# Routing two token tiles by pairs of heads during the key projection, and building one-hots for four tokens at once

## Chip, cores and metric

One core of a Trainium2 chip runs the whole kernel. The metric is the device time of one execution in microseconds; several executions are timed and their median is given. One more execution was recorded by the hardware profiler.

## What is computed

The reference is one layer of a streaming encoder on 512 tokens of width 1024. Its first sublayer mixes tokens (a combined projection, windowed attention with sinks beside an HGRN2 recurrence, gates, an output projection, LayerNorm). Its second sublayer, which the change touches, is a product-key retrieval of single-neuron experts (PEER):

```python
def block(xt):                                  # 128 tokens
    q = (xt @ wq).reshape(PEER_BLOCK, 8, 2, 128)
    s1 = jnp.einsum('thd,kd->thk', q[:, :, 0], keys[0])
    s2 = jnp.einsum('thd,kd->thk', q[:, :, 1], keys[1])
    v1, i1 = lax.top_k(s1, 16)
    v2, i2 = lax.top_k(s2, 16)
    cand = (v1[..., :, None] + v2[..., None, :]).reshape(PEER_BLOCK, 8, 256)
    sc, ci = lax.top_k(cand, 16)
    e = i1[ci // 16] * 128 + i2[ci % 16]        # take_along_axis
    g = jax.nn.softmax(sc, axis=-1)
    hid = jnp.einsum('thkd,td->thk', u[e], xt)
    out = jnp.einsum('thk,thkd->td', g * gelu(hid), v[e])
```

Each token picks 8 x 16 = 128 of 16384 experts. The layer ends with `x <- LayerNorm(alpha * x + out)`.

## The kernel before

The 512 tokens are four tiles of 128. The first sublayer runs as two "fronts": `front(A)` for tile 0 and `front(B)` for tiles 1 to 3. Each ends with the key projection (w_items of `peer_wq`, one item of 1 MB per head) and, for each head, the scores against the 128 + 128 keys (`key_scores`, copied out by ScalarE at line 969, counted by `ks_out`).

The second sublayer is computed in two ways at once.

**Gathered tiles (0 and 1).** VectorE does the routing (`route`, line 1299), which finds the top 16 by MAX8, FIND_INDEX8 and MATCH_REPLACE8, adds the candidates, takes the top 16 again and turns positions into expert numbers by one-hots of 16. A route has 17 dependent steps (`ROUTE_STEPS`). GpSimd (POOL) then gathers one row of `u` or `v` per token and pick (256 rows of 0.52 MB over the 128 tokens for a tile: 128 of u, 128 of v) into a ring of `SLOTS` = 12 buffers (line 1482), and VectorE consumes each one: a dot product for u (line 1084), a multiply-add into `acc` for v (line 1095). `rows_until(q)` (line 1077) consumes rows until q are done; it is called with hand-set counts between VectorE's other work. Rows 0 to 255 belong to tile 0, 256 to 511 to tile 1.

**Dense tiles (2 and 3).** All 16384 experts are computed for their 256 tokens, in 128 chunks of 128. `hidden(c)` on TensorE (line 784) multiplies a chunk of `u_cols` with the tokens; ScalarE applies gelu into a ring of `AHEAD` = 32 chunks (`act_ring`). The gate weights are expanded to a dense table: for each token a matmul of two one-hot matrices (`spread`, line 804), which VectorE builds in groups of four tokens (`one_hots`, lines 1379 and 1380, two buffers of one group each), and ScalarE copies each group out (`copy_gates`, line 1006). 64 groups make the table; it is stored to DRAM (`gates_d`) and read back in 16 blocks of 8 chunks. `weigh(c)` on VectorE (line 1390) multiplies the chunk's activations by it, `combine(c)` on TensorE (line 814) multiplies by a chunk of `v_cols` into four banks.

TensorE's order after the fronts is fixed: `hidden` 0 to 31, with `picks(0)` (three transposes of tile 2's picks and weights) ahead of chunk `TURN_AT`; then `spread` 0 to 63, with `picks(1)` ahead of group 32; then `combine(c)` and `hidden(c + 32)` in turn, then the last 32 `combine`. `hidden(c)` waits for gelu c - 2 to free its bank.

ScalarE's order: gelu 0 to 31, with `gate_exps(0)` ahead of chunk `EXP_AT`; `gate_exps(1)`; the copies of `spread`; then gelu 32 onward. After gelu `NORM0_W + ACT_LAG` = 23 + 25 = 48 it runs `root(0)`, the square root of the second norm of tile 0.

VectorE's order after `front(B)`: `rows_until(EARLY_ROWS)`; the routing of the dense tiles in halves of four heads (`route_half`, line 1338), with `gate_args` and `gate_weights` (subtract the greatest score; sum, reciprocal, multiply) between; `one_hots(0)`, `one_hots(1)`; then `weigh(c)` for c from 0 to 127, with work tied to chunk numbers: tile 1's two half routings after chunks 15 and 19; at c = `NORM0_W` = 23 `rows_until(256)` and tile 0's second norm; after that `rows_until(rows_at(c))`, where

```python
def rows_at(c):
    return min(4 * NE, 2 * NE + int((c - NORM0_W) * ROWS_PER_CHUNK))
```

SP issues all plain loads in order. After chunk c it loads `u_cols` c + 36, `v_cols` c + 4, and after each eighth chunk a block of gates; four buffers each for u and v. `steps(...)` issues instructions and waits for their completion, `ch.gate()` the same.

Of the kernel before, what the change touches and what calls it, by code (L numbers as in the profile page):

```python
# [12 lines left out]
P = 128  # L13
# [54 lines left out]
QUAD = 4  # L68
QUADS = ND // QUAD
GBLK = 8  # L70
TURN_AT = 22
EXP_AT = 10
FIRST_W = 16
ROUTE1_W = 4
ROWS_PER_CHUNK = 2.5
EARLY_ROWS = 224

# [95 lines left out]
def build(nc, x, xT, w_items, keysT, pos, inv_freq, sinks, lb_logits, norm_g,  # L173
          ln1, ln2, ident_d, causal_d, chunk_d, iota_d, u_rows, v_rows, u_cols, v_cols, gates_d, out):
    with ExitStack() as ctx:
# [9 lines left out]
        def view(kb, *dims, parts=P, dt=F32):  # L185
# [6 lines left out]
            if len(dims) == 1:  # L192
# [23 lines left out]
        g_buf = [view(148 + 8 * k, GROUPS, GBLK, GROUP) for k in range(2)]  # L216
        hot1 = view(164, 2, QUAD, NK)
        hot2 = view(168, 2, QUAD, NK)

# [44 lines left out]
        e12d = [e12, state_in[:, 0:2, :]]  # L264
        idxT = [[chunk_mask[:, j * P:(j + 1) * P] for j in range(3)],
                [state_in[:, 2, :], state_in[:, 3, :], normg[:, :]]]

# [238 lines left out]
        def _(pe):  # L506
# [281 lines left out]
            def picks(d):  # L788

                pe.wait_ge(pick_ready, d + 1)  # L790
                if d:
                    pe.wait_ge(g_out, d * QUADS // len(DENSE))
                flat = gate_w[:, d, :, :].rearrange("p h k -> p (h k)")
                for j, src in enumerate((e12d[d][:, 0, :], e12d[d][:, 1, :], flat)):
                    last = turn(bank[:, 6 + d, j * P:(j + 1) * P], src, ident[:, :])
                last.then_inc(pick_turned, 1)

            def spread(q):

                pe.wait_ge(hot_ready, q + 1)  # L800
                if q >= 2:
                    pe.wait_ge(g_out, q - 1)
                for j in range(QUAD):
                    last = mm(bank[:, 6 + q % 2, j * NK:(j + 1) * NK], hot1[:, q % 2, j, :], hot2[:, q % 2, j, :],  # L804
                              start=True, stop=True)
                last.then_inc(g_done, 1)
# [13 lines left out]
            for c in range(AHEAD):  # L820
                if c == TURN_AT:
                    picks(0)
                hidden(c)
            for q in range(QUADS):
                if q == QUADS // 2:
                    picks(1)
                spread(q)
# [6 lines left out]
        def _(act):  # L834
# [154 lines left out]
            def gate_exps(d):  # L989

                act.wait_ge(gate_arg, d + 1)
                fn(gate_w[:, d, :, :], gate_w[:, d, :, :], ACT.Exp).then_inc(gate_exp, 1)

            def copy_picks(d):

                act.wait_ge(pick_turned, d + 1)
                for j in range(3):
                    fn(idxT[d][j], bank[:, 6 + d, j * P:(j + 1) * P], ACT.Copy).then_inc(pick_out, 1)

# [14 lines left out]
            for c in range(AHEAD):  # L1014
                if c == EXP_AT:
                    gate_exps(0)
                if c == TURN_AT:
                    copy_picks(0)
                gelu(c)
            gate_exps(1)  # L1020
            for q in range(QUADS):
                if q == QUADS // 2:
                    copy_picks(1)
                copy_gates(q)
# [13 lines left out]
        def _(dve):  # L1038
# [298 lines left out]

            def route_half(t, half, e12, store):

                h0 = half * PH // 2  # L1340
                dve.wait_ge(B.ks_out, (h0 + PH // 2 - 1) * B.nt + t - B.t0 + 1)
                dve.sem_inc(route_gate, 1)
                route(range(h0, h0 + PH // 2), lambda b: B.s12[:, t - B.t0, (2 * h0 + b) * NK:(2 * h0 + b + 1) * NK],
                      cand, onehot, e12, store)

# [12 lines left out]

            def gate_args(d):

                v.tensor_tensor(gate_w[:, d, :, :], sco, sco[:, :, 0:1].to_broadcast([P, PH, TOPK]),
                                ALU.subtract).then_inc(gate_arg, 1)
# [7 lines left out]
            def one_hots(d):  # L1370

                dve.wait_ge(pick_out, 3 * (d + 1))
# [74 lines left out]

# [3 lines left out]
            for c in range(EXPERTS):  # L1451
                weigh(c)
                if c == FIRST_W - 1:
                    dve.wait_ge(g_done, QUADS)
                    route_half(GATHERED[1], 0, e12, store1)
                if c == FIRST_W + ROUTE1_W - 1:
                    route_half(GATHERED[1], 1, e12, store1)
                    softmax_arg()
# [90 lines left out]
```

## Time and profile before

| | us |
|---|---|
| median of 3 executions | 1749.85 (1747.1 to 1752.8) |
| profiled execution, device time | 1742.3 |
| its span in the profile | 1740.5 |
| TensorE busy | 1560.2 (90%) |
| VectorE busy | 1147.9 (66%) |
| ScalarE busy | 273.8 (16%) |
| GpSimd busy | 618.8 (36%) |
| mean granted TensorE clock | 0.954 |
| DMA, mean over the span | 296 GB/s |

PE is TensorE's matmuls, PEld its weight loads, DVE VectorE, ACT ScalarE, POOL GpSimd, SPq the queue of the engine that issues loads. A float32 matmul of the program shows as two instructions: 16 make a `hidden`, 8 a `combine`. L804 is line 804 of the kernel. In the views by time, a row gives the start in us, the duration in us, the instructions and, in brackets, the idle time of the engine before it with what released it. The engines work beside each other, so a large busy share alone does not say that an engine sets the time; the idle times and what ended them do.

### The profile page before, as it was taken

The numbers are of one execution on the slowest core, as the hardware profiler recorded it, in microseconds if no ns is written. First come the engines' busy times: TensorE is split into PE (matmuls) and PEld (weight loads), VectorE is DVE, ScalarE is ACT, GpSimd is POOL, SyncE is SP. The second block draws the span as 40 slices with busy tenths as digits, with TensorE's granted clock in tenths as the row PEclk, the third lists the DMA queues.
The fourth block names the chain that finished last, engine by engine and source line by source line (L and its number), as shares of the span: only waits on it lengthen the run. The fifth ranks groups of instructions, "written<-read, shape, count | busy, mean of one in ns | idle before, by whom it ended". The sixth has DMA issues, their size and how long they took to land.

```text
span 1740.5 us, 18273 instructions
## 1 busy us (share of the span) xinstructions
PE 1560.2 (90%) x6542; PEld 1102.0 (63%) x6542; DVE 1147.9 (66%) x2661; ACT 273.8 (16%) x545; POOL 618.8 (36%) x518
## 2 busy tenths in 40 slices
PE   8898998789987999996649996999999999999886
PEld 7798687555565568885536663666666666665332
DVE  1415899886789889979965587434554346545675
ACT  2501114610100112125530010000000000000000
POOL 0002435466764750000000065445553345434540
PEclk9898998879998999999979998999999999999988
DMA  8586877669997994443353589999999999999992
GB/s 304 198 284 247 323 259 261 230 231 397 396 371 307 381 410 164 147 131 145 146 193 136 179 313 409 374 382 404 365 357 347 369 343 371 372 355 355 395 401 97
DMA packets 143209, 515.62 MB, mean 296 GB/s; under 512 B 14608, under 2 KB 33808, under 8 KB 133648
## 3 DMA queue, kind: packets, MB, share of 16 engines
q0 software_dynamic: 74016, 269.52, 40.7%
q1 hardware_dynamic: 69104, 244.94, 37.8%
q8 instruction: 52, 0.85, 0.2%
q14 instruction: 37, 0.30, 0.0%
HBM read 495.53 MB, written 18.87 MB: 296 GB/s over the span
## 4 chain that ended last, share of the span: by engine, by line
PE 57%; DVE 24%; DMA 8%; issue 4%; POOL 3%; ACT 2%; SPq 0%; DVEq 0%; ACTq 0%
PE bank L814 22%; PE bank L784 21%; PE bank L689 6%; DVE arena L1380 4%; DVE arena L1095 3%; POOL arena L1482 3%; DMA arena<-v_d,arena 3%; DVE arena L1379 3%; DMA arena<-v_cols_d 3%; DVE arena L1084 2%; DVE arena L1290 2%; DVE arena L1286 2%; PE bank L699 1%; PE bank L701 1%; DVE arena L1295 1%
## 5 line engine op out<-in xcount | busy, mean ns | idle before, releaser
L1482 POOL DMA_INDIRECT arena<-v_d,arena x256 | 294.0, 1148 | 620.7 <-DVE arena L1095 523.6
L814 PE MATMUL bank<-arena 128*128 128x512 f32 x1024 | 462.9, 600 | 34.8 <-DMA arena<-v_cols_d 34.8
L1482 POOL DMA_INDIRECT arena<-u_d,arena x256 | 323.5, 1264 | 448.9 <-DVE arena L1084 214.3
L784 PE MATMUL bank<-arena 128*128 128x256 f32 x2048 | 460.8, 381 | 19.1 <-ACT arena L987 18.2
L784 PEld LDWEIGHTS bank<-arena 128*128 128x128 f32 x2048 | 390.5, 191 | 114.3 <-issue 64.8
L1095 DVE SCALAR_TENSOR_TENSOR arena<-arena 128x1024 f32<-128x1024 f32 x256 | 328.5, 1283 | 37.7 <-DMA arena<-v_d,arena 17.1
L814 PEld LDWEIGHTS bank<-arena 128*128 128x128 f32 x1024 | 197.0, 193 | 243.4 <-issue 219.2
L1084 DVE CUSTOM_DVE_ANT_0 arena<-arena 128x1024 f32<-128x1024 f32 x256 | 302.6, 1218 | 27.6 <-DMA arena<-u_d,arena 27.2
L1390 DVE TENSOR_TENSOR arena<-arena 128x256 f32<-128x256 f32 x128 | 52.0, 419 | 306.5 <-DMA arena<-gates_d 306.4
L987 ACT ACTIVATE arena<-bank 128x256 f32<-128x256 f32 x128 | 49.0, 385 | 698.3 <-PE bank L784 698.2
L764 PE MATMUL bank<-arena 128*128 128x128 f32 (+1 forms) x512 | 117.6, 391 | 1.4 <-ACT arena L956 1.4
L689 PE MATMUL bank<-arena 128*128 128x128 f32 (+1 forms) x512 | 115.2, 386 | 0.1
L804 PE MATMUL bank<-arena 128*128 128x128 f32 x512 | 76.1, 295 | 41.3 <-DVE arena L1380 40.0
L536 PE MATMUL bank<-arena 128*128 128x256 f32 x448 | 100.8, 388 | 3.5 <-ACT arena L848 3.5
L764 PEld LDWEIGHTS bank<-arena 128*128 128x128 f32 x512 | 80.1, 198 | 35.4 <-ACT arena L956 2.2
L689 PEld LDWEIGHTS bank<-arena 128*128 128x128 f32 x512 | 78.7, 193 | 35.6 <-issue 2.6
L804 PEld LDWEIGHTS bank<-arena 128*128 128x128 f32 x512 | 64.6, 198 | 53.0 <-DVE arena L1380 52.9
L536 PEld LDWEIGHTS bank<-arena 128*128 128x128 f32 x448 | 86.9, 195 | 16.6 <-ACT arena L848 3.9
L1006 ACT ACTIVATE arena<-bank 128x512 f32<-128x512 f32 x64 | 67.4, 1056 | 49.5 <-PE bank L804 49.4
L724 PE MATMUL bank<-arena 128*128 128x256 f32 x256 | 57.9, 388 | 8.6 <-DVE arena L1250 5.9
L524 PE MATMUL bank<-arena 128*128 128x128 f32 (+1 forms) x256 | 58.0, 391 | 7.6 <-DMA arena<-w_items_d 7.6
L1286 DVE MAX8 arena<-arena 128x8 f32<-128x128 f32 (+1 forms) x192 | 51.0, 324 | 14.0 <-ACT arena L969 10.0
(195 smaller groups left out, 1067.5 us busy)
## 6 DMA issues: line engine op xcount, KB each, us to landing
arena<-w_items_d SPq DMA_DIRECT2D x66, 1024.0 KB, 7.2
arena<-u_cols_d SPq DMA_DIRECT2D x128, 512.0 KB, 5.4
arena<-v_cols_d SPq DMA_DIRECT2D x128, 512.0 KB, 8.7
gates_d<-arena SPq DMA_DIRECT2D x8, 2048.0 KB, 6.3
arena<-gates_d SPq DMA_DIRECT2D x16, 1024.0 KB, 11.1
arena<-u_d,arena POOLq DMA_INDIRECT x256, 8.8
arena<-v_d,arena POOLq DMA_INDIRECT x256, 9.7
arena<-ln_d SPq DMA_DIRECT2D x4, 512.0 KB
```

The lines of the kernel that those rows point to most:

```text
L536: last = mm(bank[:, b % 4, 0:TW], F.act_in[:, c, t * P:(t + 1) * P], w[:, c, :], start=c == 0, stop=c == KC - 1)
L689: last = mm(bank[:, b + g, 0:n], w[:, g * KC + c, :], F.act_in[:, c, :], start=c == 0, stop=c == KC - 1)
L764: last = mm(bank[:, b % 4, 0:n], w[:, c, half * P:(half + 1) * P], F.act_in[:, c, :], start=c == 0, stop=c == KC - 1)
L784: last = mm(bank[:, 4 + c % 2, 0:ND], u_buf[:, c % UBUFS, k, :], B.act_in[:, k, B.n - ND:B.n], start=k == 0, stop=k == KC - 1)
L804: last = mm(bank[:, 6 + q % 2, j * NK:(j + 1) * NK], hot1[:, q % 2, j, :], hot2[:, q % 2, j, :], start=True, stop=True)
L814: last = mm(bank[:, 2 * n + half, :], act_ring[c % AHEAD][:, n * P:(n + 1) * P], v_buf[:, c % VBUFS, half * 512:(half + 1) * 512], start=c ...
L1006: fn(stage[g % 2][:, :, k * QUAD:(k + 1) * QUAD].rearrange("p e t -> p t e"), bank[:, 6 + q % 2, :].rearrange("p (t e) -> p t e", t=QUAD), ...
L1084: v.tensor_tensor_reduce(rows[:, s, :], rows[:, s, :], x1[:, t, :], 1.0, 0.0, ALU.mult, ALU.add, hid[:, k:k + 1]).then_inc(row_used, 1)
L1095: v.scalar_tensor_tensor(out=acc[t], in0=rows[:, s, :], scalar=wv[:, k:k + 1], in1=acc[t], op0=ALU.mult, op1=ALU.add).then_inc(row_used, 1)
L1286: ch(v.max(best(b)[:, part], values(b)))
L1380: last = v.tensor_scalar(hot2[:, q % 2, j, :], iota[:, :], i2, g, ALU.is_equal, ALU.mult)
L1482: pool.indirect_dma_start(rows[:, r % SLOTS, :], None, table, bass.IndirectOffsetOnAxis(eidx[:, t, k:k + 1], 0)).then_inc(landed[r % SLOTS ...
```

## The change

The routing of tiles 2 and 3 goes in pairs of heads instead of fours, both tiles in turn, starting after 192 rows instead of 224; a pair waits for the key scores of its own two heads and those before. Both tiles' exponentials (`EXP_AT` 15, was 10) and transposes (`TURN_AT` 18, was 22) stand among the first 32 `hidden` chunks. The one-hots of four tokens come from one comparison over 2 x 4 x 128 elements, waited for, and one multiplication over 4 x 128. The copies of the picks are two per tile instead of three. In the last phase 2.75 rows go with a chunk instead of 2.5. The core of the diff:

```diff
-TURN_AT = 22
-EXP_AT = 10
+TURN_AT = 18
+EXP_AT = 15
+PAIR = 2
-ROWS_PER_CHUNK = 2.5
-EARLY_ROWS = 224
+ROWS_PER_CHUNK = 2.75
+EARLY_ROWS = 192
...
-        hot1 = view(164, 2, QUAD, NK)
-        hot2 = view(168, 2, QUAD, NK)
+        hot = view(164, 2, 2 * QUAD, NK)
...
             for c in range(AHEAD):
                 if c == TURN_AT:
                     picks(0)
+                    picks(1)
                 hidden(c)
+            pe.wait_ge(pick_out, 2 * len(DENSE))
             for q in range(QUADS):
-                if q == QUADS // 2:
-                    picks(1)
                 spread(q)
...
-                act.wait_ge(gate_arg, d + 1)
+                act.wait_ge(gate_arg, len(DENSE) * (PH // PAIR - 1) + d + 1)
...
-                for j in range(3):
-                    fn(idxT[d][j], bank[:, 6 + d, j * P:(j + 1) * P], ACT.Copy).then_inc(pick_out, 1)
+                fn(idxT[d], bank[:, 6 + d, 0:2 * P].rearrange("p (k t) -> p k t", k=2), ACT.Copy).then_inc(pick_out, 1)
+                fn(gT[d], bank[:, 6 + d, 2 * P:3 * P], ACT.Copy).then_inc(pick_out, 1)
...
             for c in range(AHEAD):
                 if c == EXP_AT:
                     gate_exps(0)
+                    gate_exps(1)
                 if c == TURN_AT:
                     copy_picks(0)
+                    copy_picks(1)
                 gelu(c)
-            gate_exps(1)
             for q in range(QUADS):
-                if q == QUADS // 2:
-                    copy_picks(1)
                 copy_gates(q)
...
-            def route_half(t, half, e12, store):
+            def route_part(t, part, parts, e12, store):
-                h0 = half * PH // 2
-                dve.wait_ge(B.ks_out, (h0 + PH // 2 - 1) * B.nt + t - B.t0 + 1)
+                nh = PH // parts
+                h0 = part * nh
+                dve.wait_ge(B.ks_out, (h0 + nh - 1) * B.nt + t - B.t0 + 1)
...
-                    for j in range(QUAD):
-                        t = q * QUAD + j - d * P
-                        i1, i2, g = (x[:, t:t + 1] for x in idxT[d])
-                        v.tensor_scalar(hot1[:, q % 2, j, :], iota[:, :], i1, None, ALU.is_equal)
-                        last = v.tensor_scalar(hot2[:, q % 2, j, :], iota[:, :], i2, g, ALU.is_equal, ALU.mult)
-                    last.then_inc(hot_ready, 1)
+                    ts = slice(q * QUAD - d * P, (q + 1) * QUAD - d * P)
+                    both = [P, 2, QUAD, NK]
+                    out = hot[:, q % 2, :, :].rearrange("p (k j) e -> p k j e", k=2)
+                    steps(lambda: v.tensor_tensor(out, iota[:, :].unsqueeze(1).unsqueeze(1).to_broadcast(both),
+                                                  idxT[d][:, :, ts].unsqueeze(3).to_broadcast(both), ALU.is_equal))
+                    v.tensor_tensor(out[:, 1, :, :], out[:, 1, :, :],
+                                    gT[d][:, ts].unsqueeze(2).to_broadcast([P, QUAD, NK]), ALU.mult).then_inc(hot_ready, 1)
...
-            for half in range(2):
-                route_half(DENSE[0], half, e12d[0], None)
-            gate_args(0)
-            route_half(DENSE[1], 0, e12d[1], None)
-            gate_weights(0)
-            route_half(DENSE[1], 1, e12d[1], None)
-            gate_args(1)
-            one_hots(0)
-            gate_weights(1)
-            one_hots(1)
+            for part in range(PH // PAIR):
+                for d, t in enumerate(DENSE):
+                    route_part(t, part, PH // PAIR, e12d[d], None)
+                    gate_args(d, PAIR * part)
+            for d in range(len(DENSE)):
+                gate_weights(d)
+            for d in range(len(DENSE)):
+                one_hots(d)
```

The two half routings of tile 1 stay halves. `NORM0_W`, `ACT_LAG`, `FIRST_W` and the order of SP and POOL are as before.

## Rows read from the trace of the kernel before

**Rows 1.** The page's part 4: the chain that ended last, by engine.

```profile
PE 57%; DVE 24%; DMA 8%; issue 4%; POOL 3%; ACT 2%; SPq 0%; DVEq 0%; ACTq 0%
```

**Rows 2.** Busy time of each engine by stage, granted clock, DMA share.

```profile
core 0: us, PE busy (x) PEld busy (x) DVE busy (x) ACT busy (x) POOL busy (x), PEclk, DMA share, GB/s
...
773.00:893.00 120.00, 76.41 (x515) 64.44 (x513) 113.25 (x499) 69.82 (x70) 0.00 (x0) 0.97 0.31 128
...
1047.00:1064.00 17.00, 0.21 (x2) 0.11 (x1) 11.13 (x13) 2.10 (x4) 7.38 (x8) 0.64 1.03 409
...
1064.00:1200.00 136.00, 136.00 (x469) 90.78 (x470) 79.33 (x146) 7.36 (x20) 73.84 (x58) 0.98 1.00 389
...
1200.00:1500.00 300.00, 300.00 (x1044) 198.18 (x1044) 136.93 (x216) 17.14 (x45) 125.42 (x103) 1.00 0.95 363
...
1593.00:1740.50 147.50, 115.28 (x258) 50.24 (x256) 96.09 (x108) 2.28 (x5) 51.76 (x46) 0.90 0.78 295
```

**Rows 3.** TensorE in order of time: start, duration, instructions, idle before.

```profile
660.15 41.68 PE L784 MATMUL bank<-arena 128*128 128x256 f32 x192 [0.83 <-DMA arena<-u_cols_d]
...
703.27 34.77 PE L784 MATMUL bank<-arena 128*128 128x256 f32 x160 [1.45 <-ACT arena L987]
...
772.75 1.95 PE L804 MATMUL bank<-arena 128*128 128x128 f32 x16
...
890.78 1.16 PE L804 MATMUL bank<-arena 128*128 128x128 f32 x8 [0.65 <-DVE arena L1380]
...
1063.92 6.09 PE L784 MATMUL bank<-arena 128*128 128x256 f32 x16 [16.79 <-ACT arena L987]
...
1642.67 29.18 PE L814 MATMUL bank<-arena 128*128 128x512 f32 x64 [8.07 <-DMA arena<-v_cols_d]
...
1680.41 44.51 PE L814 MATMUL bank<-arena 128*128 128x512 f32 x96 [8.57 <-DMA arena<-v_cols_d]
```

**Rows 4.** VectorE in order of time, same columns.

```profile
568.93 36.01 DVE L1095 SCALAR_TENSOR_TENSOR arena<-arena 128x1024 f32<-128x1024 f32 x26 [0.47 <-DVE arena L1095]
...
643.68 1.64 DVE L1286 MAX8 arena<-arena 128x8 f32<-128x128 f32 x8
...
645.46 0.09 DVE L1290 MATCH_VALUE_LOAD arena<-arena 128x8 f32 x1
...
672.13 1.64 DVE L1286 MAX8 arena<-arena 128x8 f32<-128x128 f32 x8 [0.18 <-DVE arena L1326]
...
773.84 0.29 DVE L1379 TENSOR_SCALAR arena<-iota,chunk_mask 128x128 f32<-128x128 f32 x1 [10.86 <-PE bank L804]
...
831.84 0.29 DVE L1379 TENSOR_SCALAR arena<-iota,state_in 128x128 f32<-128x128 f32 x1 [2.87 <-ACT normg L998]
...
1007.77 27.68 DVE L1095 SCALAR_TENSOR_TENSOR arena<-arena 128x1024 f32<-128x1024 f32 x20
...
1057.19 2.67 DVE L1095 SCALAR_TENSOR_TENSOR arena<-arena 128x1024 f32<-128x1024 f32 x2 [2.45 <-DMA arena<-v_d,arena]
```

**Rows 5.** ScalarE in order of time, same columns.

```profile
598.82 1.28 ACT L969 ACTIVATE arena<-bank 128x256 f32<-128x256 f32 x3
...
701.12 0.31 ACT L992 ACTIVATE arena<-arena 128x128 f32<-128x128 f32 x1 [4.48 <-DVE arena L1361]
...
891.98 1.03 ACT L1006 ACTIVATE arena<-bank 128x512 f32<-128x512 f32 x1 [0.77 <-PE bank L804]
...
1061.88 0.20 ACT L1012 ACTIVATE rstd<-rstd 128x1 f32<-128x1 f32 x1 [28.61 <-DVE rstd L1272]
```

**Rows 6.** VectorE's groups by shape: busy us, mean ns, idle before.

```profile
L1307 DVE TENSOR_TENSOR arena<-arena 128x1024 f32<-128x1024 f32 x6 | 7.3, 1218 | 0.0
...
L1275 DVE TENSOR_SCALAR arena<-arena,mv,rstd 128x1024 f32<-128x1024 f32 x8 | 6.5, 813 | 0.3
...
L1235 DVE TENSOR_TENSOR arena<-arena,rms 128x512 f32<-128x512 f32 x4 | 2.8, 692 | 0.1
```

**Rows 7.** The second one-hot of a token, line 1380: ns min/median/max.

```profile
L1380 DVE TENSOR_SCALAR arena<-iota,chunk_mask x128: 334/340/354, 759.5 to 827.9; 128x128 f32<-128x128 f32 x128
```

More of the change, by code:

```diff
@@ L264, in build @@
         e12d = [e12, state_in[:, 0:2, :]]
-        idxT = [[chunk_mask[:, j * P:(j + 1) * P] for j in range(3)],
-                [state_in[:, 2, :], state_in[:, 3, :], normg[:, :]]]
+        idxT = [chunk_mask[:, 0:2 * P].rearrange("p (k t) -> p k t", k=2), state_in[:, 2:4, :]]
+        gT = [chunk_mask[:, 2 * P:3 * P], normg[:, :]]
         A = Front("a", 0, 1, 0, sem)
@@ L790, in picks @@
                 pe.wait_ge(pick_ready, d + 1)
-                if d:
-                    pe.wait_ge(g_out, d * QUADS // len(DENSE))
                 flat = gate_w[:, d, :, :].rearrange("p h k -> p (h k)")
@@ L803, in spread @@
                 for j in range(QUAD):
-                    last = mm(bank[:, 6 + q % 2, j * NK:(j + 1) * NK], hot1[:, q % 2, j, :], hot2[:, q % 2, j, :],
+                    last = mm(bank[:, 6 + q % 2, j * NK:(j + 1) * NK], hot[:, q % 2, j, :], hot[:, q % 2, QUAD + j, :],
                               start=True, stop=True)
@@ L1336, in softmax_arg @@
                 v.tensor_tensor(gexp, sco, sco[:, :, 0:1].to_broadcast([P, PH, TOPK]), ALU.subtract).then_inc(gexp_arg, 1)
-            def route_half(t, half, e12, store):
-                h0 = half * PH // 2
-                dve.wait_ge(B.ks_out, (h0 + PH // 2 - 1) * B.nt + t - B.t0 + 1)
+            def route_part(t, part, parts, e12, store):
+                nh = PH // parts
+                h0 = part * nh
+                dve.wait_ge(B.ks_out, (h0 + nh - 1) * B.nt + t - B.t0 + 1)
                 dve.sem_inc(route_gate, 1)
-                route(range(h0, h0 + PH // 2), lambda b: B.s12[:, t - B.t0, (2 * h0 + b) * NK:(2 * h0 + b + 1) * NK],
-                      cand, onehot, e12, store)
+                route(range(h0, h0 + nh), lambda b: B.s12[:, t - B.t0, (2 * h0 + b) * NK:(2 * h0 + b + 1) * NK],
+                      cand[:, 0:nh, :, :], onehot[:, :, 0:nh * TOPK, :], e12, store)
             def weights(t):
@@ L1357, in normalise, with gate_args @@
                 steps(lambda: v.tensor_tensor(g, g, gsum.unsqueeze(2).to_broadcast([P, PH, TOPK]), ALU.mult))
-            def gate_args(d):
-                v.tensor_tensor(gate_w[:, d, :, :], sco, sco[:, :, 0:1].to_broadcast([P, PH, TOPK]),
+            def gate_args(d, h0):
+                hs = slice(h0, h0 + PAIR)
+                v.tensor_tensor(gate_w[:, d, hs, :], sco[:, hs, :], sco[:, hs, 0:1].to_broadcast([P, PAIR, TOPK]),
                                 ALU.subtract).then_inc(gate_arg, 1)
@@ L1370, in one_hots @@
             def one_hots(d):
-                dve.wait_ge(pick_out, 3 * (d + 1))
+                dve.wait_ge(pick_out, 2 * (d + 1))
                 for q in range(d * QUADS // len(DENSE), (d + 1) * QUADS // len(DENSE)):
@@ L1454, in _ @@
                     dve.wait_ge(g_done, QUADS)
-                    route_half(GATHERED[1], 0, e12, store1)
+                    route_part(GATHERED[1], 0, 2, e12, store1)
                 if c == FIRST_W + ROUTE1_W - 1:
-                    route_half(GATHERED[1], 1, e12, store1)
+                    route_part(GATHERED[1], 1, 2, e12, store1)
                     softmax_arg()
```

## The prediction

> **What bounds the kernel now.** I read the page first, then the busy time by stage, then each engine's own order of time, because the page's shares mix stages with different limits. By the page the chain that ended last is 57% TensorE and 24% VectorE [rows 1]. The table by stage [rows 2] says where each one rules. From 773 to 893 us, the expansion of the gate weights (`spread`), VectorE is busy 113.3 of 120 us and TensorE 76.4: VectorE is the limit. From 1064 to 1500 us TensorE is busy the whole time: 6.9 us per chunk of `combine` plus `hidden`. The DMA is close behind it there: 389 GB/s with no TensorE idle up to 1200, 363 GB/s after. From 1047 to 1064 TensorE does nothing (0.2 of 17 us). After 1593 it is busy 115 of 147.5 us.
>
> TensorE's order of time [rows 3] shows the four places that the change can touch: the 32 early `hidden` chunks from 660.15, 3.45 us each (34.77 us for ten), with one stop of 1.45 us at 703.27; `spread` from 772.75 to the end of ScalarE's last copy at 893.0 [rows 5]; a stop of 16.79 us that ends at 1063.92; and two stops of 8.07 and 8.57 us in the tail, both for `v_cols`.
>
> The stop before 1063.92 has its cause two engines away. ScalarE's `root(0)` stands in its program right after gelu 48 and waits for the first second-norm; it ran at 1061.88 after 28.6 us of waiting for VectorE [rows 5]. Every later gelu is queued behind it, so `hidden` 51 finds no free bank. VectorE is late because at chunk 23 it does the rest of tile 0's rows at one go, 32 rows, from 1007.77 to 1059.86 [rows 4]. This wait **is on the path**.
>
> **The change, part by part.**
>
> *Fewer rows early.* `EARLY_ROWS` goes from 224 to 192. The rows must still reach 256 at chunk 23, so that block becomes 64 rows, and `root(0)`, `NORM0_W` and `ACT_LAG` stay where they are. What VectorE saves before the routing it pays there. Price of one row: 27.68 us / 20 = 1.384 us in the undisturbed part of that block, the same as 36.01 / 26 before the routing [rows 4]; the whole block with its gaps is 52.1 / 32 = 1.63. The additional 32 fall where TensorE already stands, so `u_cols` and `v_cols` no longer compete and I take the small price: 32 x 1.384 = **+44.3 us**, all of it TensorE standing. Bounds: 43 us (1.34 each, half of a pair's 2.67) and 52.
>
> *Routing by pairs of heads, earlier.* Before, 26 rows start at 568.93 and 22 more follow (five further runs in the same view) until the routing at 643.68 [rows 4]; 32 fewer leave 16, so VectorE is free at about 591 us (568.93 + 16 x 1.385). The first pair needs the scores of head 1, whose copies start at 598.82 [rows 5]; of its three copies two are needed, 599.7. A half of four heads takes 672.13 - 643.68 = 28.45 us. A route has 17 dependent steps (`ROUTE_STEPS`), and each ends in a gap (645.46 less the end 645.32 is 0.14 us) plus the last instruction's own latency, about 0.09: 17 x 0.23 = 3.9 us that do not shrink with the number of heads. The rest halves: (28.45 - 3.9) / 2 + 3.9 = 16.2 us, with its `gate_args` 16.35. Eight parts: 131 us, against 114 for four halves, so the routing ends at 730.5 rather than 759. The bounds are 14.2 (everything halves) and 18; I take 16.2 since the gaps are visible.
>
> That the routing ends earlier buys nothing: `spread` stands behind `hidden` 31 on TensorE's queue, and only two groups of one-hots fit ahead of it (before, VectorE already waited 10.86 us at 773.84 for this) [rows 4]. What is late next: both `gate_exps` now stand before gelu 15 and wait for the **last** pair of tile 2 and of tile 3. Gelu 15 is due at 715; TensorE gets through `hidden` 16, to 718.9 (660.15 + 17 x 3.454), and stops. Before, the restart came 2.15 us after the exponential started (701.12 to 703.27) [rows 3, 5]; so it now comes at about 730.5 + 0.3 + 2.15 = 732.9. That is 14 us of stop instead of 1.45. The restart is slower as well: after the stop at 1063.92, whose window has a granted clock of 0.64, the next 16 matmuls took 6.09 instead of 3.45 us [rows 2, 3]. 14.0 - 1.45 + 2.6 = **+15.1 us**. Bounds: -1.5 (no stop) and +30 (18 us a part).
>
> *One-hots of four tokens in one comparison.* Old: eight instructions per group; from the third group at 773.84 to the last at 827.9 + 0.34, 30 groups, 1.81 us each [rows 4, 7]. New: one TENSOR_TENSOR over 1024 elements, a wait for it, one over 512. Rows of those sizes: 1218 and 692 ns; a scalar comparison streams faster (813 ns for 1024) [rows 6], and the new form gives that up. Start to start: 1.22 + 0.03 + (0.69 - 0.08 overlap with the next) = 1.86 us, 62 x 0.05 = +3.1. Bounds 1.8 and 1.95. The Trainium skill, "VectorE: DVE Perf Modes", section "The DRAIN you can't avoid", says that the next operation does not start until the pipe is empty; by that alone the overlap would be gone and the group would take 1.94 us, +5 us more over the stage. The old one-hots speak against it: the longer of each pair takes 340 ns, and yet eight instructions start within 1.81 us, 227 ns each [rows 7].
>
> *No break between the tiles.* All picks are turned before `spread`. Of the stage's 120.3 us, 1.1 pass before the third group, 62 x 1.81 = 112.4 in groups and 2.3 after the last; 4.5 are left for the break between the tiles, in which VectorE waited until 831.84 [rows 3 to 5]. They go; the second exponential, which stood before the first copy, hid behind VectorE. With the slower groups: 3.1 - 4.5 = **-1.4 us** (bounds +5 and -7). TensorE's turns of both tiles and ScalarE's four copies (six before) lie beside `hidden`: the turns wait for the second `gate_weights`, some 2 us after the last exponential, while `hidden` 17 runs (3.45 us); if that cover is gone, `hidden` 18 waits a microsecond. SP's queue keeps its order. POOL issues the same gathers, only its pause starts 32 rows sooner, and the transfers of those rows move to the block at chunk 23, where they are in the price of a row.
>
> *2.75 rows per chunk.* Rows per chunk rise, bytes per 6.9 us chunk by 0.25 x 0.524 MB = 0.13 MB, 19 GB/s: 363 becomes 382, under the 389 that ran with no TensorE idle [rows 2]. I cost it at nothing, to +15 if the DMA can't. In the tail the rows end at chunk 117 instead of 126. The first stop (8.07) stays, as its block still has 22 rows; the second (8.57 before 1680.41, and 96 matmuls in 44.5 us instead of 41.2) has no gathers beside it and goes: -12; the first may grow by 2. **-10 us** (bounds 0 and -22, both stops with their slow restarts).
>
> **Sum.** 15.1 - 1.4 + 44.3 - 10 = +48 us. The profiled execution took 1742.3 us (span 1740.5), 7.6 under the median of 1749.85; on it 1790, on the median **1798**.
>
> **Rivals.**
>
> *A. The routing is faster than I count* (parts of 14.3 us, done by 715). Then the gate exponentials hardly hold gelu 15, the +15.1 becomes -1.5: +31, 1781. For it: the instructions do halve. Against it: the gaps between steps. Chance 0.14.
>
> *B. The DMA is the limit once the rows are denser.* If nothing over 363 GB/s is sustained, the 16.8 MB of the 32 moved rows cost up to 34 us of TensorE waiting for `u_cols` between 1110 and 1600, on top of the sum less the overlap with the tail: 1818. For it: 363 is what the long stretch shows. Against it: 389 in the stretch before with no idle. Chance 0.10.
>
> *C, on the other side: cheap one-hots.* Place: `spread`. If the broadcast comparison runs two elements a cycle, VectorE needs under 1 us per group, and ScalarE's copies (about 1 us) pace the stage: 64 us instead of 119, -54: 1744, faster. It decides when a group takes under 1.09 us ((119 - 48 - 3.5) / 62). Against it: the two sizes of two-tensor operations lie (1218 - 692) / 512 = 1.03 ns per element apart [rows 6]. Chance 0.03. The Trainium skill, same page, section "The perf-mode tier table (the rule you actually need)", gives fp32 `tensor_tensor` one element a cycle and only `tensor_scalar` two, which would bar this case.
>
> *D. The additional rows cost TensorE nothing*, because they are served while it still works (its stop came 39 us after the block's start). The sum falls to +4: 1754, no change. Against it: 64 rows need 88 us at the best price, and `root(0)` is in ScalarE's way regardless. Chance 0.05.
>
> **Numbers.** My case 0.66, A 0.14, B 0.10, C 0.03, D 0.05, other 0.02. My case's own range, from the bounds of its terms, is 1783 to 1815; with A and B 1772 to 1820, which leaves out about 2 in 10. About 0.3% (5 us) is what a measurement of this kernel can tell from no change. Faster 0.04, same 0.04, slower 0.92.
>
> **What the profile of the changed kernel would show.** TensorE's stop that ended at 1063.92 should be about 60 us long and end near 1122, again released by ScalarE after `root(0)`; VectorE should have some 64 rows in one run ahead of it. A stop of about 14 us should begin near 719, with ScalarE waiting for the last `gate_args` near 730. VectorE should stand idle from about 740 to the start of `spread` near 788, and a group of `spread` should take 1.86 us with no break at token 128. `v_cols` should stop TensorE once in the tail, not twice. I am wrong if the block at chunk 23 doesn't hold TensorE (D), if no stop appears near 719 (A), if `hidden` waits for `u_cols` after 1130 (B), or if a group takes near 1 us (C).

## The result and the profile after

| | before | after |
|---|---|---|
| median | 1749.41 us (1747.1 to 1752.8, 4 executions) | 1802.74 us (1797.8 to 1804.9, 4 executions) |
| ratio after / before | | 1.0284, interval 1.0256 to 1.0311 |
| profiled execution, span | 1740.5 us | 1803.1 us |
| mean granted TensorE clock | 0.954 | 0.938 |

The changed kernel is 2.8% slower: +53 us by the medians, +50 by the ratio. The first experiment repeats the comparison and gives +44 and +47.

The page of the changed kernel, with its span, its busy times and the engines of the chain that ended last, answers to [rows 1]:

```profile
span 1803.1 us, 17974 instructions
PE 1567.6 (87%) x6542; PEld 1109.3 (62%) x6542; DVE 1159.8 (64%) x2319; ACT 271.3 (15%) x541; POOL 606.5 (34%) x518
PE 65%; DVE 23%; DMA 4%; issue 3%; ACT 3%; POOL 1%; SPq 1%; another core or an unknown queue 0%; DVEq 0%; ACTq 0%
```

The page says little: TensorE's work grew by 7 us, VectorE's by 12. The time is in TensorE's stops. Its own order of time in the changed kernel, with the stop ahead of a row in brackets, answers to [rows 3]:

```profile
673.99 58.95 PE L784 MATMUL bank<-arena 128*128 128x256 f32 x272 [1.15 <-DMA arena<-u_cols_d]
746.17 6.57 PE L784 MATMUL bank<-arena 128*128 128x256 f32 x16 [13.23 <-ACT arena L985]
...
801.58 1.95 PE L802 MATMUL bank<-arena 128*128 128x128 f32 x16
...
918.63 1.16 PE L802 MATMUL bank<-arena 128*128 128x128 f32 x8 [0.70 <-DVE arena L1380]
937.65 6.40 PE L812 MATMUL bank<-arena 128*128 128x512 f32 x8 [17.86 <-DMA arena<-v_cols_d]
...
1137.39 5.53 PE L784 MATMUL bank<-arena 128*128 128x256 f32 x16 [62.49 <-ACT arena L985]
...
1666.15 41.36 PE L812 MATMUL bank<-arena 128*128 128x512 f32 x96
1715.81 71.67 PE L812 MATMUL bank<-arena 128*128 128x512 f32 x160 [8.30 <-DMA arena<-v_cols_d]
```

Three stops matter. The one before 1137.39 was 16.79 us and is 62.49. The one before 746.17 is 13.23 us, where there was one of 1.45. In the tail one stop for `v_cols` is left of two. Cut at the first `hidden`, the first matmul of `spread`, the first `combine` and the last 32 `combine`, the two profiles compare so. Two of the cuts of before are not among [rows 3]; they are here:

```profile
910.08 6.21 PE L814 MATMUL bank<-arena 128*128 128x512 f32 x8 [18.14 <-DMA arena<-v_cols_d]
...
1593.23 41.36 PE L814 MATMUL bank<-arena 128*128 128x512 f32 x96
```

| stage | before | after | difference | forecast |
|---|---|---|---|---|
| everything up to `hidden` 0 | 660.15 | 673.99 | +13.8 | (not touched) |
| `hidden` 0 to 31 | 112.60 | 127.59 | +15.0 | +15.1 |
| `spread` up to `combine` 0 | 137.33 | 136.07 | -1.3 | -1.4 |
| `combine` 0 to 95 with `hidden` 32 to 127 | 683.15 | 728.50 | +45.4 | +44.3 |
| last 32 `combine` | 147.27 | 136.95 | -10.3 | -10 |
| sum without the first line | 1080.35 | 1129.1 | +48.8 | +48 |

VectorE's order of time in the changed kernel answers to [rows 4]. The first three rows are the last early rows and the first two pairs of the routing, the fourth the last `gate_args`, the last two the greater part of the block at chunk 23:

```profile
581.66 22.12 DVE L1092 SCALAR_TENSOR_TENSOR arena<-arena 128x1024 f32<-128x1024 f32 x16 [0.46 <-DVE arena L1092]
613.32 0.88 DVE L1283 MAX8 arena<-arena 128x8 f32<-128x128 f32 x4 [9.54 <-ACT arena L967]
...
629.59 0.87 DVE L1283 MAX8 arena<-arena 128x8 f32<-128x128 f32 x4
...
743.79 0.19 DVE L1360 TENSOR_TENSOR arena<-arena 128x32 f32<-128x32 f32 x1
...
1035.53 27.67 DVE L1092 SCALAR_TENSOR_TENSOR arena<-arena 128x1024 f32<-128x1024 f32 x20
...
1089.01 44.34 DVE L1092 SCALAR_TENSOR_TENSOR arena<-arena 128x1024 f32<-128x1024 f32 x32 [1.96 <-DMA arena<-v_d,arena]
```

A pair with its part of the gate work takes 629.59 - 613.32 = 16.27 us. The block at chunk 23 holds 64 rows, from 1035.53 to 1133.35; its last 32 take 1.386 us each. ScalarE in the changed kernel shows what hangs on both, the second gate exponential and the square root of tile 0's norm:

```profile
744.02 0.31 ACT L990 ACTIVATE arena<-arena 128x128 f32<-128x128 f32 x1 [15.95 <-DVE arena L1360]
...
1135.35 0.20 ACT L1010 ACTIVATE rstd<-rstd 128x1 f32<-128x1 f32 x1 [74.31 <-DVE rstd L1269]
```

Each is followed by TensorE's restart 2.0 to 2.2 us later. Busy time by stage in the changed kernel, with the columns of [rows 2], in order `spread`, the stop, the two stretches behind it, and the tail:

```profile
801.60:920.90 119.30, 75.21 (x513) 63.28 (x511) 113.53 (x124) 68.19 (x65) 0.00 (x0) 0.99 0.31 128
...
1075.00:1137.00 62.00, 0.00 (x0) 0.00 (x0) 50.99 (x45) 1.62 (x3) 42.04 (x40) 0.54 1.03 410
1137.00:1273.00 136.00, 135.60 (x470) 90.58 (x471) 84.94 (x155) 7.80 (x21) 76.02 (x61) 0.98 0.99 384
1273.00:1573.00 300.00, 300.00 (x1044) 198.13 (x1043) 150.57 (x223) 17.05 (x45) 137.60 (x116) 1.00 1.00 387
1666.00:1803.10 137.10, 113.18 (x258) 49.58 (x256) 71.12 (x88) 2.27 (x5) 27.96 (x26) 0.91 0.70 257
```

For 62 us TensorE does nothing while the DMA moves 410 GB/s, most of it VectorE's rows. The 32 moved rows cost TensorE nothing where they stood before; here each costs it about 1.4 us.

### The profile page after: what moved, and what is told of

Its sections match the earlier page's. It is cut to its first block, busy times and chain, and to the rows that moved or that the text cites. A ratio compares the mean times of both kernels' runs of the same rounds, so it can differ in the third digit from the quotient of the medians.

```text
span 1803.1 us, 17974 instructions
## 1 busy us (share of the span) xinstructions
PE 1567.6 (87%) x6542; PEld 1109.3 (62%) x6542; DVE 1159.8 (64%) x2319; ACT 271.3 (15%) x541; POOL 606.5 (34%) x518
## 4 chain that ended last, share of the span: by engine, by line
PE 65%; DVE 23%; DMA 4%; issue 3%; ACT 3%; POOL 1%; SPq 1%; another core or an unknown queue 0%; DVEq 0%; ACTq 0%
PE bank L812 22%; PE bank L784 19%; PE bank L689 6%; DVE arena L1092 5%; DVE arena L1378 4%; PE bank L764 4%; PE bank L536 4%; PE bank L524 3%; DVE arena L1380 2%; DVE arena L1287 2%; DVE arena L1283 2%; DMA arena<-v_cols_d 2%; POOL arena L1480 1%; PE bank L699 1%; PE bank L701 1%
## 5 line engine op out<-in xcount | busy, mean ns | idle before, releaser
L1480 POOL DMA_INDIRECT arena<-u_d,arena x256 | 311.5, 1217 | 452.0 <-DVE arena L1081 219.9
L985 ACT ACTIVATE arena<-bank 128x256 f32<-128x256 f32 x128 | 48.8, 383 | 725.6 <-PE bank L784 680.1
L764 PE MATMUL bank<-arena 128*128 128x128 f32 (+1 forms) x512 | 123.5, 400 | 11.3 <-issue 9.9
L689 PE MATMUL bank<-arena 128*128 128x128 f32 (+1 forms) x512 | 114.0, 384 | 0.4 <-DMA arena<-w_items_d 0.4
L1378 DVE TENSOR_TENSOR arena<-iota,chunk_mask 128x1024 f32<-128x1024 f32 x32 | 39.0, 1220 | 53.4 <-PE bank L802 45.4
```

The costliest lines, as they stand in the source:

```text
L689: last = mm(bank[:, b + g, 0:n], w[:, g * KC + c, :], F.act_in[:, c, :], start=c == 0, stop=c == KC - 1)
L764: last = mm(bank[:, b % 4, 0:n], w[:, c, half * P:(half + 1) * P], F.act_in[:, c, :], start=c == 0, stop=c == KC - 1)
L1378: steps(lambda: v.tensor_tensor(out, iota[:, :].unsqueeze(1).unsqueeze(1).to_broadcast(both), idxT[d][:, :, ts].unsqueeze(3).to_broadcast( ...
L1480: pool.indirect_dma_start(rows[:, r % SLOTS, :], None, table, bass.IndirectOffsetOnAxis(eidx[:, t, k:k + 1], 0)).then_inc(landed[r % SLOTS ...
```

## The experiments

Each was timed against the kernel before on the same chip. I compare profiled executions from `hidden` 0 to the end ("the second part"), since the part ahead of it turned out to vary by itself: 1080.35 us before, 1129.1 after. Two executions of the changed kernel differ by 1 us in it. A difference of medians and the ratio of the same comparison can lie up to 4 us apart; where it matters, both are given. Edits that add or drop lines shift the numbers of the lines below them by up to three.

**1. The change once more** (no edit). The profile of before had reached `hidden` 0 13.8 us sooner than that of after, in a part that the change does not touch until VectorE's rows. Is that a cost of the change?

> The changed kernel as it is, a second time. In its first profile the rows after the layer norms of the front start at 572.96 us instead of 560.22, in a part that the change does not touch, with TensorE stopping some ten times for nothing that the profile shows between 170 and 185 us. Theory: that was one execution; here the front ends within 3 us of 560, the span is 1740.5 + 49 = 1790 us, and the median lies 48 to 50 us over the kernel before. Rival: the changed program brings the slower front with it (its instructions lie elsewhere in memory): again about 573 us and 1803 us, median 53 or more over the kernel before.

Measured: 1802.58 against 1758.38 us, ratio 1.0265 (1.0238 to 1.0292). `Hidden` 0 is at 671.24, so the late start came back (I had expected an early one and a span of 1790 us, not 1799.3), and the second part is 1128.06, +47.7. By this run alone the late start looked like the change's. The runs that follow refute it: every edit of the kernel *before* was late as well (671.16, 674.74, 685.98, 673.88). Among the profiled executions, the early start belongs to the one of before. The two differences of medians, +53 and +44, stand on either side of the +48 of the stages.

**2. Fewer early rows alone**, in the kernel before.

```diff
-EARLY_ROWS = 224
+EARLY_ROWS = 192
```

> The kernel before with EARLY_ROWS 192 alone. Theory (the additional 32 rows are paid at chunk 23 while TensorE stands): +44.3 us for the rows; the halves of four heads then end earlier (tile 2 waits for the scores of head 3 at 623 and of head 7 at 660, done by 688), so the exponential no longer holds gelu 10: -1.45. About +43 us, 1792; the stop that ended at 1063.92 is 61 us long. Rival D (these rows cost TensorE nothing): 0 to +5 us.

Measured: 1797.51 us, 1.0239 (1.0204 to 1.0274), that is +39 us by the medians and +42 by the ratio; the second part is 1793.5 - 671.16 = 1122.3, +42.0 (+46.2 in the stage of the rows, where I had +44.3, and 1.2 to 1.7 less in each of the other three). This one constant makes four fifths of the loss or more. TensorE in this kernel:

```profile
671.16 76.21 PE L784 MATMUL bank<-arena 128*128 128x256 f32 x352 [0.94 <-DMA arena<-u_cols_d]
...
1117.64 6.70 PE L784 MATMUL bank<-arena 128*128 128x256 f32 x16 [62.87 <-issue]
```

The stop is that of the changed kernel, 62.87 us for 62.49, although nothing else was changed. The first row runs 352 matmuls through, so the 1.45 us stop of before is absent. The expectation put this down to the 32 fewer rows. Experiments 3, 4 and 8 refute that, which keep the 224 rows and have no such stop either. In experiment 3:

```profile
674.74 76.21 PE L784 MATMUL bank<-arena 128*128 128x256 f32 x352 [1.21 <-DMA arena<-u_cols_d]
```

The 32 early chunks take 110.91 us in all four of these kernels and 112.60 in the one profile of before. There the first gate exponential came 41.0 us after `hidden` 0 (701.12 - 660.15), in experiment 3 it came 36.5 us after it: the small stop goes with the early start of that one execution. The releaser is named "issue" here and in the repeat; in both, as in the changed kernel, ScalarE's gelu 49 runs only after `root(0)`.

**3. Denser rows alone**, in the kernel before.

```diff
-ROWS_PER_CHUNK = 2.5
+ROWS_PER_CHUNK = 2.75
```

> The kernel before with 2.75 rows per chunk alone. Theory: no stop of TensorE between 1064 and 1593, rows done at chunk 117, the second stop for v_cols in the tail gone: -10 us, 1739 (bounds 0 and -22). Rival B (the DMA does not sustain more than 363 GB/s): hidden waits for u_cols after 1110, +10 to +30 us.

Measured: 1744.91 us, 0.9938 (0.9916 to 0.9959), -11 us by the ratio and -13 by the medians (forecast -10). The second part is 1739.8 - 674.74 = 1065.1, -15.3: 11.8 in the tail, 1.7 the small stop that only before has, the rest in between. This is the rival of the DMA limit put to its test, and busy time by stage in this kernel answers it:

```profile
1075.00:1211.00 136.00, 135.91 (x469) 90.75 (x470) 84.54 (x154) 7.50 (x20) 76.77 (x60) 0.98 1.02 399
1211.00:1511.00 300.00, 300.00 (x1045) 198.18 (x1044) 150.92 (x223) 17.05 (x45) 135.19 (x117) 1.00 1.00 386
```

386 GB/s over 300 us, and TensorE is never idle: the 363 GB/s of before [rows 2] was what was asked for, not what could be had. One `v_cols` stop of 8.16 us is left in the tail. This part of the change is a gain.

**4. One-hots of four tokens alone**, in the kernel before (with the two copies of picks and the buffer that they need).

```diff
-                    for j in range(QUAD):
...
+                    steps(lambda: v.tensor_tensor(out, ..., ALU.is_equal))
+                    v.tensor_tensor(out[:, 1, :, :], ..., ALU.mult).then_inc(hot_ready, 1)
```

> The kernel before with the one-hots of four tokens in one comparison and the merged copies of the picks, everything else in its old place, the break between the tiles included. Theory: a group takes 1.86 us instead of 1.81, +3.1 us over 62 groups, 1753. Rival C (the broadcast comparison runs two elements a cycle): under 1.1 us a group, -45 us or more. Rival (no overlap with the next group): 1.94 us a group, +8 us.

Measured: 1761.54 us, 1.0015 (0.9995 to 1.0035), +3 us and within what can be told from none. `Spread` took 919.85 - 796.89 = 123.0 us, against 120.3. The groups of VectorE by shape in this kernel:

```profile
L1378 DVE TENSOR_TENSOR arena<-iota,state_in 128x1024 f32<-128x1024 f32 x32 | 39.0, 1220 | 3.1 <-ACT normg L997 2.8 <-PE bank L803 0.3
...
L1380 DVE TENSOR_TENSOR arena<-arena,chunk_mask 128x512 f32<-128x512 f32 x32 | 22.1, 692 | 1.1
```

1.220 us and 0.692 us are the 1.218 and 0.692 of other two-tensor operations of those sizes [rows 6]: a broadcast comparison with `is_equal` runs no faster. There is no gain from having 384 instructions fewer: by the two sizes, (1220 - 692) / 512 = 1.03 ns per element, the elements are most of the cost. Rival C falls here too.

**5. The change, with the early rows of before.**

```diff
-EARLY_ROWS = 192
+EARLY_ROWS = 224
```

> The changed kernel with EARLY_ROWS back at 224, so that the block at chunk 23 has 32 rows again and the routing by pairs starts 32 rows (44 us) later. Theory: one stop is traded for the other. The stop at chunk 23 shrinks from 62.5 to about 17 us, the one before hidden 17 grows from 13.2 to about 57 us, since the last pair's gate_args come 44 us later: 0 to -3 us against the changed kernel. Rival (the early stop depends little on the routing's end, the change loses by the rows alone): -44 us.

Measured: 1795.84 us, 1.0233 (1.0204 to 1.0262), against the change's 1.0265 and 1.0284: -6 to -9 us; the second part is 1124.2, -4.9. TensorE in this kernel:

```profile
788.91 5.29 PE L784 MATMUL bank<-arena 128*128 128x256 f32 x16 [55.26 <-ACT arena L985]
...
1132.97 5.63 PE L784 MATMUL bank<-arena 128*128 128x256 f32 x16 [17.64 <-ACT arena L985]
```

The 32 rows go back ahead of the routing, the stop at chunk 51 falls from 62.49 to 17.64 us, and the stop before the gate exponentials rises from 13.23 to 55.26. The two parts of the change are tied: with the exponentials at chunk 15, a later routing costs at `hidden` 17 about what an earlier one costs at chunk 23.

**6. The change, with the exponentials and turns six chunks later.**

```diff
-TURN_AT = 18
-EXP_AT = 15
+TURN_AT = 24
+EXP_AT = 21
```

> The changed kernel with EXP_AT 21 (15) and TURN_AT 24 (18). The last gate_args come 69.8 us after hidden 0 starts, gelu 20 is due at 21 x 3.454 = 72.5. Theory: the stop of 13.2 us before hidden 17 and its slow restart go, -15 us against the changed kernel, all else equal. Rival (the stop is not the exponentials but something else in hidden's way, or spread then waits for the picks): less than -5 us.

Measured: 1784.04 us, 1.0171 (1.0144 to 1.0197); the second part is 1110.9, -18.2 against the change. TensorE in this kernel runs all 24 chunks ahead of the turns through, and the late stop is unchanged:

```profile
674.52 83.12 PE L784 MATMUL bank<-arena 128*128 128x256 f32 x384 [1.33 <-DMA arena<-u_cols_d]
...
1120.19 5.26 PE L784 MATMUL bank<-arena 128*128 128x256 f32 x16 [62.49 <-ACT arena L985]
```

A stop costs more than its length: 13.23 us, and 3.1 for the 16 matmuls after it (6.57 instead of 3.45). Together they are 16.4 us, just what the early stage became shorter by (127.59 to 111.23). The remaining 1.9 us lie in the three later stages, at most 0.8 in each; the repeat of the changed kernel differs by up to 0.55 in a stage from its first execution. The early stop was a matter of one constant.

**7. That, with 28 rows in the gap ahead of the one-hots and 24 in the wait for the gates.** VectorE has two gaps: after the routing, until `spread` starts, and after tile 1's first half routing, while it waits for the third block of gates (chunks 16 to 23). The trace of before shows the second one as 35.85 us:

```profile
976.12 1.43 DVE L1390 TENSOR_TENSOR arena<-arena 128x256 f32<-128x256 f32 x4 [35.85 <-DMA arena<-gates_d]
```

```diff
+MID_ROWS = 220
+GAP_ROWS = 244
...
+            rows_until(MID_ROWS)
             for d in range(len(DENSE)):
                 one_hots(d)
...
                     route_part(GATHERED[1], 0, 2, e12, store1)
+                    rows_until(GAP_ROWS)
```

> As c2_exp21, and the 64 rows are taken up where VectorE stands idle: 28 after the gate weights of tile 3 and before the one-hots, 24 after the first half routing of tile 1 (where VectorE waits 36 us for gates_d), so that 12 are left at chunk 23. Theory: the rows cost TensorE only by when they are done; the stop of 62.5 us and its slow restart go entirely, -15 - 65 + 2 (spread starts some 2 us later) = -78 us against the changed kernel, which is 30 us or more under the kernel before. Rival (the rows are bound by the DMA, and what is moved collides with u_cols and v_cols there): a new stop of TensorE between combine 5 and 15 or in spread, gain under 50 us.

Measured: 1732.49 us, 0.9884 (0.9857 to 0.9912). That is 52 us less than experiment 6 and 67 to 70 less than the change (by the two ratios); I had expected 78; the profiles differ by 69.4. The stop of 62 us is gone, with the norm and `root(0)` where they were and as many rows to transfer, which settles its cause: it was where the rows stood, not the norm itself nor the DMA. The remainder is in TensorE's rows at the start of `spread`:

```profile
791.32 3.63 PE L804 MATMUL bank<-arena 128*128 128x128 f32 x16 [9.52 <-DVE arena L1382]
```

The 28 rows ran to 789.3, past the start of `spread`: too many for the gap.

**8. Rows in the gates' wait alone**, in the kernel before.

```diff
+GAP_ROWS = 248
...
                     route_half(GATHERED[1], 0, e12, store1)
+                    rows_until(GAP_ROWS)
```

> The kernel before with 24 of the 32 rows of chunk 23 taken up after the first half routing of tile 1 instead. Theory: the stop of 16.8 us that ended at 1063.92 and its slow restart (2.6) go: -19 us against the kernel before. Rival (the DMA or POOL would hold TensorE anyway): 0 to -5 us.

Measured: 1734.20 us, 0.9886 (0.9860 to 0.9913), -19 us by the medians, as forecast, and -18.7 in the stage of the stop. No stop at `hidden` 51; both tail stops stay (8.07, 8.02). VectorE in this kernel, the last rows put in and the first `weigh`:

```profile
983.57 2.67 DVE L1096 SCALAR_TENSOR_TENSOR arena<-arena 128x1024 f32<-128x1024 f32 x2 [0.53 <-DMA arena<-v_d,arena]
...
1002.81 1.43 DVE L1391 TENSOR_TENSOR arena<-arena 128x256 f32<-128x256 f32 x4 [16.57 <-DMA arena<-gates_d]
```

The wait of 35.85 us has become 16.57, with the rows ahead of it.

**9 and 10. What is left of the change's idea.** Both have exponentials and turns of experiment 6, old one-hots, 20 rows in the first gap and 24 in the second (so 20 are left for chunk 23); the first has 2.75 rows per chunk, the second 3.

```diff
-MID_ROWS = 220
-GAP_ROWS = 244
+MID_ROWS = 212
+GAP_ROWS = 236
```

> c3_gaps with 20 rows before the one-hots instead of 28 (there VectorE came to the first one-hots at 789, 7 us after hidden 31 had ended), 24 after tile 1's first half as there, 20 left at chunk 23, and the one-hots in the old form of eight instructions. Theory: spread starts as hidden ends (-9.5 us), a group takes 1.81 us (-3.1), the 20 rows at chunk 23 end before TensorE would stop: 1720, 32 under the kernel before. Rival (the rows that are left hold root(0) again): a stop at hidden 51, 1725 or more.

> d1_fit with 3 rows per chunk instead of 2.75: 0.25 x 0.524 MB more in 6.9 us, 19 GB/s, from 386 to about 405 GB/s in the middle stretch; rows end at chunk 108. Theory: that is at the DMA's limit, the rows come later than asked, TensorE is not stopped since weigh runs ahead, and the last stop for v_cols (8.3 us) goes or shrinks: 0 to -10 us against d1_fit. Rival: hidden or combine waits for u_cols or v_cols between 1060 and 1590, +5 to +20 us.

Measured: 1728.97 us (0.9862, 0.9845 to 0.9880) and 1725.75 us (0.9859, 0.9836 to 0.9882): the same. The first was to come to 1720 unless the stop at chunk 51 came back, and that came back. TensorE in experiment 9, then in experiment 10:

```profile
1060.03 6.49 PE L786 MATMUL bank<-arena 128*128 128x256 f32 x16 [8.63 <-ACT arena L987]
...
1639.86 71.94 PE L814 MATMUL bank<-arena 128*128 128x512 f32 x160 [8.75 <-DMA arena<-v_cols_d]
```

```profile
1066.83 5.42 PE L786 MATMUL bank<-arena 128*128 128x256 f32 x16 [12.41 <-ACT arena L987]
...
1613.96 99.31 PE L814 MATMUL bank<-arena 128*128 128x512 f32 x224 [4.59 <-DMA arena<-v_cols_d]
```

20 rows at chunk 23 were too many, because chunk 23 itself is reached later once rows stand in the second gap (last section). Three rows per chunk halve the tail's stop, from 8.75 to 4.59 us, and the tail is 4.2 us shorter. Two stops ahead of it take that back: 12.41 us at chunk 51 instead of 8.63, and 1.93 at `hidden` 31. The greater number of rows acts only behind chunk 23, so these two are not shown to come from it. The DMA had more to give: in experiment 10 it moved 400 GB/s with TensorE never idle.

```profile
1211.00:1511.00 300.00, 300.00 (x1046) 198.47 (x1045) 165.66 (x228) 17.16 (x45) 150.47 (x124) 1.00 1.02 400
```

**11. The best of both**: the kernel before, with its routing in halves, its 224 rows and its old one-hots; both tiles' picks turned before `spread`; 24 rows in the wait for the gates; 2.75 rows per chunk.

```diff
-ROWS_PER_CHUNK = 2.5
+ROWS_PER_CHUNK = 2.75
+GAP_ROWS = 248
+EXP1_AT, TURN1_AT = 29, 31
...
+                if c == TURN1_AT:
+                    picks(1)
...
-                if q == QUADS // 2:
-                    picks(1)
...
                     route_half(GATHERED[1], 0, e12, store1)
+                    rows_until(GAP_ROWS)
```

> The kernel before, its routing in halves of four heads after 224 rows and its one-hots kept; only the picks and exponentials of both tiles ahead of spread (the second at hidden 29 and 31), 24 rows after tile 1's first half routing, 2.75 rows per chunk. Theory (pairs of heads and the earlier routing buy nothing, every gain lies in the three other edits): -18.7 (stop at chunk 23) - 4.5 (break between the tiles) - 10 (tail) = -33 us against the kernel before, 1720, the same as d1_fit within 3 us. Rival (earlier routing is worth something of its own): 5 us or more over d1_fit.

Measured: 1720.48 us (1717.9 to 1723.5), 0.9821 (0.9806 to 0.9837), -31 us. TensorE in this kernel, the early `hidden`, the first `combine` and the tail:

```profile
672.55 76.52 PE L786 MATMUL bank<-arena 128*128 128x256 f32 x352 [0.87 <-DMA arena<-u_cols_d]
...
916.49 5.32 PE L814 MATMUL bank<-arena 128*128 128x512 f32 x8 [17.81 <-DVE arena L1392]
...
1630.09 70.44 PE L814 MATMUL bank<-arena 128*128 128x512 f32 x160 [8.34 <-DMA arena<-v_cols_d]
```

`Spread` lasts 898.7 - 784.1 = 114.6 us instead of 120.3, there is no stop at chunk 51, and one in the tail. It is 1.8% faster than before, and by the two ratios some 4.4% faster than the change, with neither the pairs nor the one comparison. I had expected it within 3 us of experiment 9, and it is 8.5 us faster. The profiles differ by 13.7 us, of which the stop of 8.63 and its slow restart (3.0) are 11.7. That stop comes from the 20 rows that experiment 9 leaves at chunk 23, against 8 here, so the two don't compare the routings cleanly; they show no gain from the earlier one.

## Why the prediction was right

**The sum** was +48 on a profile, 1798 on the median; 1802.74 came, within the likeliest case's own range, and the stages gave +48.8. The two comparisons of medians straddle it. The part ahead of `hidden` 0 moves from one profiled execution to another: 660.15 in before, 669.64 to 674.74 in eleven others, 685.98 in experiment 4. That it also moves the medians is likely but not shown. The range of 1783 to 1815 is not what its terms add up to: their bounds, all summed one way, give 1762 and 1852. That 1802.74 lies within the narrower one bears out the sizes of the terms, not the bounds.

**Fewer rows early, +44.3**: measured +45.4 in its stage, and alone +46.2 in its stage and +42.0 in the second part (+39 in the medians). The price of a row, 1.384 us, held: 1.386 in the last 32. That was the choice that mattered, the undisturbed price and not 1.63. With its gaps the whole block grew from 52.1 us to 97.8, 45.7 for 32 rows. Rival D (the rows cost nothing) is out: 62.49 us of stop, released through `root(0)`.

**The exponentials' stop, +15.1**: measured +15.0. A pair with its `gate_args` took 16.27 us where I had 16.35, the stop was 13.23 (14.0 forecast) and the restart 6.57 (6.09 assumed). The -1.45 in the sum is luck: the stop that it takes off stands in the one profile of before and in none of the other kernels with that routing. Against their 110.91 us the change made the stage 16.7 us longer, and the sum would be some 50. The last `gate_args` came 69.8 us after `hidden` 0 (743.79 - 673.99), where I had 730.5 - 660.15 = 70.4. In absolute time the two were 13.3 and 13.8 us late, which cancels: the scores and `hidden` come from the same front, and VectorE waited 9.54 us for them ahead of its first pair. Rival A needed parts of 14.3 us. What spoke against it was a part of the time that does not shrink with the number of heads. The measured 16.27 bears it out: without `gate_args` it is about 16.1, so against the 28.45 for four heads two heads add 12.3 us, and 3.8 are left (3.9 in the forecast). That these are the latency of the 17 steps is argued; no run varies the steps.

**One-hots and no break, -1.4**: measured -1.3 in the stage. A group takes 1.862 us: 58 groups take 918.63 - 810.62 = 108.01. The sentence that the prediction took from the Trainium skill, page "VectorE: DVE Perf Modes", section "The DRAIN you can't avoid", would have given 1.94. The same section of the Trainium skill goes on to say that a next operation that is not held back starts earlier. The prediction left this out, and the trace agrees with it, with an overlap of some 0.08 us. The Trainium skill, same page, section "The perf-mode tier table (the rule you actually need)", was right about the comparison: one element a cycle, and the trace has 1.03 ns more for each further element.

**2.75 rows per chunk, free, tail -10**: measured 384 and 387 GB/s with TensorE busy throughout, and -10.3. Alone it gave -11.8 in the tail. Rival B is out. Its price was not well founded: 16.8 MB at 363 GB/s are 46 us; the 34 us follow from 0.13 MB more in each of the 94 chunks from 23 to 117.

**What I had not foreseen** is only that the loss is avoidable within the same design: I priced the stop at chunk 51 as given by the block of 64 rows, and did not say that VectorE stands idle for 35.85 us before it. Experiments 7, 8 and 11 put rows there.

## What to carry to other kernels

Work that is moved off one engine's crowded stretch has to land somewhere: follow it to its due time (here 256 rows before tile 0's norm) and price it there by the time per item, which went from 0 to 1.386 us of TensorE's standing for each row. Before an early stage is reordered, look for where the engine already waits (35.85 us for the gates, here), since filling that wait gave 19 us with one call, while no run shows a gain from routing earlier. Where two parts of a change are tied by one wait, as the exponentials' place and the early rows are, taking one of them back moves the loss instead of removing it (5 us of 49 in experiment 5); a change of several parts is best run apart, for here one part (2.75 rows) was worth -11 us and was lost in a sum of +48.

## What the hardware showed that I had not expected

**TensorE stands without a named cause in the front.** The same stretch of the front by the busy time, with the columns of [rows 2], first of before, then of the changed kernel with its row of the table of waits (us, times, longest):

```profile
170.00:182.00 12.00, 12.00 (x66) 8.98 (x65) 8.48 (x25) 3.69 (x8) 7.94 (x8) 1.00 1.01 412
```

```profile
170.00:182.00 12.00, 4.03 (x14) 2.62 (x13) 11.05 (x33) 0.28 (x1) 9.26 (x10) 0.71 1.02 413
...
PE bank L764 <- issue: 9.9, 12, 1.6
```

In the same program lines, TensorE did 66 matmuls in these 12 us in one execution and 14 in the other, in stops of up to 1.6 us that no engine and no DMA of the trace ends. Every profiled execution but that of before shows them at this place. Of the 18 us from 168 to 186 TensorE was busy for 18.0 in before, 8.0 to 9.4 in ten others, and 13.2 and 13.6 in experiments 6 and 7; the repeat shows a granted clock of 0.56 from 170 to 182. They don't account for the whole late start: experiment 6 lost less here and reached `hidden` 0 as late as the rest (674.52). The DMA moves 412 and 413 GB/s in the two, so its load alone does not tell them apart. The cause stays open.

**A load of 1 MB beside gathers takes three times as long.** The third block of gates took 7.2 us from issue to landing before; between 960 and 1020 us the DMA moved 189 GB/s. With 24 rows gathered beside it, in experiment 8, it took 22.1, at 374 GB/s over the same 60 us. The other four kernels with rows in this wait show 22.1 to 22.3, the changed kernel, without them, 7.3. SyncE's row of its issue in experiment 8:

```profile
980.66 0.43 SPq L479 DMA_DIRECT2D arena<-gates_d  x1
```

It was weighed from 1002.81, 81.2 us after the first `combine` (921.61); before, that distance was 976.12 - 910.08 = 66.0. So filling VectorE's wait lengthened it by 15 us, and its later work moved by as much: the block at chunk 23 began 97.7 us after the first `combine` before, and 112.9 in experiment 8. That is what experiment 9 had left out: its 20 rows at chunk 23 started late enough for 8.6 us of stop.

**A stop costs 2 to 3 us beyond its length.** The first `hidden` (16 matmuls) after a stop of 8 us or more took 5.3 to 6.7 us in these runs instead of 3.45. The stretch of the long stop in the changed kernel shows a granted clock of 0.54, near the lower of the clock's two levels (1.2 of 2.4 GHz).
